# Eight picks of the first head sent ahead, and weights and sums moved around the attention

### What does this kernel compute?

```python
mod = silu(c) @ w_ada + b_ada                         # shift, scale, gate: 6 x 1024
h = rms_norm(x, g_pre_mix) * (1 + sc1) + sh1
p = h @ w_in
conv = silu(layer_norm(depthwise_conv31(glu(p[:, :1024]))))          # 512 channels
att = neighbourhood_attention(q, k, v, k_ctx, v_ctx, rpb)            # 8 heads x 64
x = x + gt1 * rms_norm(concat([conv, att]) @ w_out, g_post_mix)
h = rms_norm(x, g_pre_ffn) * (1 + sc2) + sh2
qh = h @ w_q                                          # 8 heads x 2 halves x 128
s1, i1 = top_k(qh[0] @ keys[0].T, 16)                 # each head, each half
s2, i2 = top_k(qh[1] @ keys[1].T, 16)
top, pos = top_k(s1[:, None] + s2[None, :], 16)
idx = i1 * 128 + i2 at pos                            # 16 of 16384 experts
f = sum(softmax(top) * gelu(h . u_emb[idx]) * v_emb[idx])
x = x + gt2 * rms_norm(f, g_post_ffn)
```

### Which lines change?

It moves three sums of `w_ada` blocks among the last convolution taps, four more around the layer norm, and one behind the first two scores; VectorE now adds fourteen blocks and TensorE two. It has three buffers of turned probabilities in place of two. The output weights are issued with at most two outstanding, and ahead of the gate's vectors. The first head's key scores of one half are made in the middle of the other half's query projection, its search goes half by half, and its 16 picks become two groups of eight, each with indices of its own. Cut to its core:

```diff
+        PROBS = 3
-        probT = qkv.take(2, TT * P)
+        probT = qkv.take(PROBS, TT * P)
...
-        MODS_BEFORE_CENTRED = 2
+        MOD_AT_TAP = {18: 0, 21: 1, 24: 2}
...
-        EARLY = KD + 1
-        ROW_SUMS = NADA - 3
+        EARLY = KD
+        ROW_SUMS = NADA - 2
...
             sp.wait_ge(piece_mm, len(pieces))
-            sp.dma_start(g_post1, io["g_rows"][0]).then_inc(grow_in, 16)
             for k in range(0, KD, 2):
+                if k >= 4:
+                    sp.wait_ge(wout_in[k // 2 - 2], 16)
                 sp.dma_start(w_out[:, k:k + 2], io["w_out"][k * P:(k + 2) * P, :].rearrange("(k p) n -> p k n", p=P))\
                   .then_inc(wout_in[k // 2], 16)
...
+            sp.wait_ge(wout_in[KD // 2 - 2], 16)
+            sp.dma_start(g_post1, io["g_rows"][0]).then_inc(grow_in, 16)
             load_query_weights(0)
+            sp.dma_start(g_post2, io["g_rows"][1]).then_inc(grow_in, 16)
             for m in range(EARLY + ADAS, NADA):
                 load_mod(m)
-                if m == NADA - 2:
+                if m == EARLY + ADAS:
                     load_query_weights(1)
...
             scores(1)
+            turn_probs(0)
             project_v(CA + 2)
-            turn_probs(0)
             turn_probs(1)
...
+            def first_search():
+                pe.wait_ge(wq_in[0], 16)
+                query_terms(0, 0, range(KD)).then_inc(q_mm, 1)
+                query_terms(0, 1, range(KD // 2))
+                pe.wait_ge(keys_in, 16)
+                pe.wait_ge(gate_read, 2)
+                pe.wait_ge(cols_done, 2)
+                key_score(0, 0)
+                query_terms(0, 1, range(KD // 2, KD)).then_inc(q_mm, 1)
+                key_score(0, 1)
...
             def gather(n):
-                if n % TOPK == 0:
-                    pool.wait_ge(idx_done, n // TOPK + 1)
+                if n in (0, EIGHT):
+                    pool.wait_ge(idx_done, n // EIGHT + 1)
+                elif n % TOPK == 0:
+                    pool.wait_ge(idx_done, n // TOPK + 2)
                 if n == 0:
                     pool.wait_ge(col_mm, 1)
+                if n == 7:
+                    pool.wait_ge(gate_read, 4)
...
                 if tap in LO_AT_TAP:
                     split_weights(LO_AT_TAP[tap])
+                if tap in MOD_AT_TAP:
+                    add_mod(MOD_AT_TAP[tap])
...
             channel_sum(conv)
-            for m in range(MODS_BEFORE_CENTRED):
-                add_mod(m)
-            split_weights(len(tiles) - 1)
+            add_mod(3)
...
-            for m in range(MODS_BEFORE_CENTRED, EARLY):
-                if m == 4:
-                    v.wait_ge(sq_done, 1)
-                    channel_sum(conv_sq)
-                add_mod(m)
+            split_weights(len(tiles) - 1)
+            add_mod(4)
+            v.wait_ge(sq_done, 1)
+            channel_sum(conv_sq)
+            add_mod(5)
...
+            add_mod(6)
...
             biased_scores(0)
             biased_scores(1)
+            add_mod(7)
...
+            def route_first():
+                banks_ = [bank(SC_BANKS[s])[:, 0:PK] for s in range(2)]
+                v.wait_ge(s_mm, 1)
+                c.up(nc.vector.max(best[:, 0, 0:8], banks_[0]))
...
+                v.wait_ge(s_mm, 2)
+                c.up(nc.vector.max(best[:, 1, 0:8], banks_[1]))
...
+                candidates()
+                c.up(nc.vector.max_index(at[:, 1, 8:16], best[:, 1, 8:16], rest[:, 1, :]))
+                first_top(0)
+                where_top_eight()
+                for k0 in (0, EIGHT):
+                    if k0:
+                        without_top()
+                        next_top()
+                        where_top()
+                    shifts(k0, EIGHT)
+                    differences(EIGHT)
+                    ranks(EIGHT)
+                    mark(EIGHT)
+                    for s in range(2):
+                        pick(s, EIGHT)
+                    collect(EIGHT)
+                    indices(0, k0, EIGHT)
```

More of the change, by code:

```diff
@@ L159, in build @@
         x_own = sb("x_own", D)
-        g_post2 = sb("g_post2_row", D)
         shift2 = sb("shift2", KD)
@@ L185, in build @@
         g_post1 = wide.take(D)
+        g_post2 = wide.take(D)
         wq_first = wide.take(2, D)
@@ L524, in _ @@
             sp.dma_start(macc[0:1].rearrange("p a n -> p (a n)"), io["b_rows"]).then_inc(brow_in, 16)
+            for i in range(6, 8):
+                load_tile(i)
             for m in range(ADAS):
-                for i in range(6 + 2 * m, 8 + 2 * m):
+                for i in range(8 + 2 * m, 10 + 2 * m):
                     load_tile(i)
                 load_mod(m)
-            for i in range(14, 18):
+            for i in range(16, 18):
                 load_tile(i)
@@ L658, in _ @@
                 project(number[("q", t, OWN0)], 1, i, OWN)
-                if t == 1:
+                if t == 2:
                     pe.wait_ge(conv_summed, 1)
@@ L714, in turn_probs @@
                 if u == 0:
-                    pe.wait_ge(act_read, len(by_act))
+                    pe.wait_ge(act_read, len(by_act) - 1)
                 if u >= 1:
@@ L743, in outputs @@
                         last = nc.tensor.matmul(bank(O_BANK)[HD * j:HD * j + HD, cols], v_sb[rows, b, d0:d0 + HD],
-                                                probT[rows, j, b * P:(b + 1) * P], start=(b == 0), stop=(b == TT - 1))
+                                                probT[rows, u % PROBS, b * P:(b + 1) * P], start=(b == 0), stop=(b == TT - 1))
                 last.then_inc(out_mm, 2)
@@ L750, in mix @@
                     pe.wait_ge(swished, CC)
+                    pe.wait_ge(act_read, len(by_act))
                 if k == 0 and h == 1:
@@ L804, in tokens_of_h2, with query_terms, key_score @@
                 last.then_inc(h2_ps_done, 1)
+            def query_terms(h, s, ks):
+                for k in ks:
+                    if h == 0 and s == 0 and k in h2T_by_act:
+                        pe.wait_ge(h2T_act, h2T_by_act.index(k) + 1)
+                    if h == 0 and s == 0 and k in h2T_by_dve:
+                        pe.wait_ge(h2T_dve, h2T_by_dve.index(k) + 1)
+                    last = nc.tensor.matmul(bank(Q_BANKS[s])[:, 0:P], wq[h][:, s, k * P:(k + 1) * P],
+                                            h2T[:, k, :], start=(k == 0), stop=(k == KD - 1))
+                return last
+            def key_score(h, s):
+                pe.wait_ge(q_out, 2 * h + s + 1)
+                if h >= 1:
+                    pe.wait_ge(s_out, 2 * h + s - 1)
+                nc.tensor.matmul(bank(SC_BANKS[s])[:, 0:PK], qh[:, s, :], keys_sb[:, 2 * h + s, :],
+                                 start=True, stop=True).then_inc(s_mm, 1)
+            def first_search():
[8 more added lines that the diff above has]
+                key_score(0, 1)
             def queries(h):
@@ L809, in queries @@
                 for s in range(2):
[L810 to L820, removed]
+                    pe.wait_ge(q_out, 2 * h + s - 1)
+                    query_terms(h, s, range(KD)).then_inc(q_mm, 1)
             def key_scores(h):
[L823 to L826, removed]
                 for s in range(2):
[L828 to L833, removed]
+                    key_score(h, s)
             def add_rows(b):
@@ L848, in add_rows @@
                     last.then_inc(f_mm, 1)
-            for h in range(3):
+            first_search()
+            tokens_of_h2()
+            for m in range(2, 4):
+                gate_rows(m)
+            for h in range(1, 3):
                 queries(h)
                 key_scores(h)
[L854 to L857, removed]
             for b in range(BATCHES):
@@ L961, in _ @@
                     take(i)
-                if n == number[("q", 2, OWN0)]:
+                if n == number[("v", 3, 0)]:
                     square_conv()
@@ L965, in _ @@
             conv_deviation()
+            swish_conv()
             read_piece(spread)
-            swish_conv()
             def probs(u):
@@ L975, in copy_probs @@
                 act.wait_ge(prob_turned, u + 1)
-                if u >= 2:
-                    act.wait_ge(out_mm, u - 1)
-                nc.scalar.copy(probT[:, u % 2, 0:HALF], banks(PT_BANKS)[:, 0:HALF]).then_inc(pT_act, 1)
+                if u >= PROBS:
+                    act.wait_ge(out_mm, u - PROBS + 1)
+                nc.scalar.copy(probT[:, u % PROBS, 0:HALF], banks(PT_BANKS)[:, 0:HALF]).then_inc(pT_act, 1)
             def copy_out(g):
@@ L993, in _ @@
                     probs(2 * g)
+                if g == 1:
+                    read_piece(spread + 2)
                 copy_probs(2 * g - 1)
@@ L1257, in copy_probs @@
                 v.wait_ge(prob_turned, u + 1)
-                if u >= 2:
-                    v.wait_ge(out_mm, u - 1)
+                if u >= PROBS:
+                    v.wait_ge(out_mm, u - PROBS + 1)
                 full = (TT - 1) * P
                 rows = last_rows(u)
```

(122 more changed lines are left out.)

6 lines of the change are left out of this document (2 added, 4 removed).

### What does the profiler show before the change?

The page is one execution under the profiler, slowest core; times in us unless marked ns, Lnnn a source line. Parts: engine busy times, 40 slices in busy tenths (PEclk is TensorE's granted clock), DMA queues, the critical chain, the costliest instruction groups (busy, mean ns, idle before and its releaser), DMA issues.

```text
span 628.2 us, 6013 instructions; the slowest of 8 cores (619.4 to 628.2 us)
## 1 busy us (share of the span) xinstructions
PE 469.3 (75%) x1892; PEld 234.5 (37%) x1892; DVE 372.1 (59%) x997; ACT 168.7 (27%) x402; POOL 124.4 (20%) x139
## 2 busy tenths in 40 slices
PE   2468899997998667677696687687766777577765
PEld 0037655554555642243252343234322222222322
DVE  0059899987864966555655555555555654444434
ACT  1168542235514121311311311221131121111113
POOL 2000000000000333232232232332323232222200
PEclk9997999999999898898897998888979788988888
DMA  8993988397999699999999999999999999999991
GB/s 226 347 312 118 299 275 251 117 318 278 310 323 336 216 297 345 331 343 343 337 334 343 336 328 347 336 340 332 335 346 340 339 341 340 330 340 340 345 339 71
DMA packets 30289, 191.94 MB, mean 306 GB/s; under 512 B 3313, under 2 KB 3569, under 8 KB 9649
## 3 DMA queue, kind: packets, MB, share of 16 engines
q0 software_dynamic: 18432, 134.23, 62.9%
q1 hardware_dynamic: 11826, 57.34, 28.2%
HBM read 191.03 MB, written 0.52 MB: 305 GB/s over the span
## 4 chain that ended last, share of the span: by engine, by line
DMA 54%; PE 18%; DVE 18%; issue 4%; ACT 3%; SPq 2%; POOL 0%; DVEq 0%; ACTq 0%
DMA ada_reg<-in_peer_uv,idx 44%; PE ps L843 10%; DMA wide_reg<-in_w_in_t 5%; DVE conv_reg L1205 5%; DMA wide_reg<-in_peer_uv,idx 4%; DVE macc L1191 2%; PE ps L758 2%; DMA ada_reg<-in_w_ada 2%; DVE wide_reg L1132 2%; DVE wide_reg L1512 1%; DVE wide_reg L1154 1%; PE ps L818 1%; PE ps L610 1%; SPq L497 1%; PE ps L743 1%
## 5 line engine op out<-in xcount | busy, mean ns | idle before, releaser
L1512 DVE CUSTOM_DVE_ANT_0 wide_reg<-wide_reg,ps 128x1024 f32<-128x1024 f32 x63 | 77.0, 1222 | 86.5 <-DMA wide_reg<-in_peer_uv,idx 86.5
L1108 POOL DMA_INDIRECT ada_reg<-in_peer_uv,idx x52 | 48.9, 940 | 310.6 <-DVE idx L1452 207.2
L1512 DVE CUSTOM_DVE_ANT_0 wide_reg<-ada_reg,ps 128x1024 f32<-128x1024 f32 x52 | 63.5, 1221 | 67.6 <-DMA ada_reg<-in_peer_uv,idx 67.4
L1057 ACT ACTIVATE conv_reg<-conv_reg 128x2 f32<-128x2 f32 (+1 forms) x65 | 13.3, 205 | 292.9 <-DVE conv_reg L1512 292.9
L843 PE MATMUL ps<-ada_reg,conv_reg 128*128 128x512 f32 x112 | 60.2, 687 | 32.3 <-ACT conv_reg L1051 30.9
L843 PE MATMUL ps<-wide_reg,conv_reg 128*128 128x512 f32 x120 | 68.4, 719 | 20.2 <-ACT conv_reg L1051 20.2
L1108 POOL DMA_INDIRECT wide_reg<-in_peer_uv,idx x63 | 59.0, 937 | 113.7 <-PE ps L843 112.3
L843 PE MATMUL ps<-wide_reg 128*128 128x512 f32 x132 | 69.7, 677 | 14.7 <-ACT wide_reg L1051 14.7
L610 PE MATMUL ps<-wide_reg 128*128 128x158 bf16 (+2 forms) x480 | 56.7, 281 | 7.1 <-DVE wide_reg L1154 4.2
L843 PE MATMUL ps<-ada_reg,wide_reg 128*128 128x512 f32 x96 | 44.2, 603 | 15.9 <-ACT wide_reg L1051 15.9
L843 PEld LDWEIGHTS ps<-wide_reg 128*128 128x128 f32 x132 | 28.5, 222 | 56.6 <-issue 34.7
(11 more groups left out here) (206 smaller groups left out, 554.9 us busy)
## 6 DMA issues: line engine op xcount, KB each, us to landing
ada_reg<-in_w_ada SPq DMA_DIRECT2D x20, 1024.0 KB, 9.2
wide_reg<-in_w_in_t SPq DMA_DIRECT2D x20, 512.0 KB, 6.7
wide_reg<-in_w_out SPq DMA_DIRECT2D x4, 1024.0 KB, 14.1
qkv_reg<-in_wq_t SPq DMA_DIRECT2D x4, 1024.0 KB, 22.0
slab_reg<-in_xs SPq DMA_DIRECT2D x6, 512.0 KB, 23.1
qkv_reg<-in_w_ada SPq DMA_DIRECT2D x3, 1024.0 KB, 22.4
slab_reg<-in_wq_t SPq DMA_DIRECT2D x3, 1024.0 KB, 13.2
slab_reg<-in_bias SPq DMA_DIRECT2D x5, 288.0 KB, 8.1
```

Source lines behind the costliest of these rows:

```text
L1057: nc.scalar.activation(gelu[:, cols], dots[:, cols], ACT.Gelu_apprx_tanh).then_inc(gelu_done, 1)
L1108: pool.indirect_dma_start(uv_buf[n % PAIR_BUFS], None, io["peer_uv"], bass.IndirectOffsetOnAxis(ap=idx[:, n:n + 1], axis=0)).then_inc(uv_i ...
L1512: nc.vector.tensor_tensor_reduce(prod, uv_buf[n % PAIR_BUFS][:, 0:D], banks(Y_BANKS), 1.0, 0.0, ALU.mult, ALU.add, dots[:, n:n + 1]).then_ ...
```

### How fast was the old version?

| what | before |
|---|---|
| median of 3 runs | 630.2 us (629.26 to 632.01) |
| the profiled execution | 630.0 us, span 628.2 us |
| spans of the 8 cores | 619.4 to 628.2 us |
| busy share PE, DVE, ACT, POOL | 75%, 59%, 27%, 20% |
| share of the chain that ended last: DMA, PE, DVE | 54%, 18%, 18% |
| DMA bytes of the core | 191.94 MB, of which 134.23 MB are picks |
| TensorE makes the first attention scores (L708) | at 139.96 us, for 1.67 us |
| last attention projection on TensorE before the scores are needed (L610) | at 141.56 us, for 5.35 us |
| SyncE issues the output weights (L545) | from 154.07 us |
| end of the output projection (L758) | at 190.6 us |
| first pick issued (L1108) | at 212.06 us |

### What was predicted before the run?

From first to last gather the kernel was taken as transfer-bound at 334 GB/s. Gathers starting about 7 us sooner (attention 4, search 3) were counted as 5.5 us gained because transfers are conserved: 624.7 us, range 620.5 to 629.

### Faster or slower?

Run time went down by 0.64%.

The changed kernel takes 626.04 us in the median against 629.45 us for the kernel before in runs beside it: ratio 0.9936, 95% interval 0.9917 to 0.9956. The profiled execution took 624.92 us; its slowest core, core 0, has a span of 623.1 us, and the spans lie between 614.9 and 623.1 us.

The account below looks back on a forecast made before the run.

Parts of the forecast that it names:

- The search's 3 us: First head's search: early key scores, eight picks at a time and halved wide steps together save about 3 us.
- the other eight picks: Second group of the first head's picks: come 4 us later, hidden under eight transfers of 3.1 us.
- The attention's gain at the end of the output projection: Scores read about 5 us sooner; with the third probability buffer, 4 us gained at the output projection's end.
- The first pick at about 205 us: Start of the gathers: attention and search together bring the first gather to about 205 instead of 212.06 us.
- counter-case: Output weights and late gate columns idle or delay DMA, output projection waits, weights pile onto gathers: 630 us; slower overall 0.05.
- The conservation of transfers: From 152 us on, 18 MB of weights need about 56 us at 334 GB/s, up to 208 us.
- the idle time of the DMA engines between 202 and 213 us: Stretch around the first gather, 0.65 busy: can absorb about 4 of the 7 us.
- the rest of the 5.5 us: Beyond the absorbed 4 of 7 us, the remainder shares the engines with query weights; 5.5 us gained in all.

Follow-up runs that it names:

- the attention part alone: The changed kernel without its search part, the first head searched as before with 16 indices at once; 627.86 us, ratio 0.9977 against the kernel before.

### Why was the prediction right in direction and too large?

Forecast were 624.7 us, a range of 620.5 to 629 and a gain of 5.5 us; measured were 626.04 us against 629.45, ratio 0.9936 (0.9917 to 0.9956).

**The main cause of the outcome** is how many bytes a core has moved when its transfers become continuous. In the picks' stage every core of every profiled kernel moves 337 to 339 GB/s between 230 and 600 us, so the end follows, but for a neighbour that is through early, from what lies behind it at 230. The slowest core before had 61.4 MB behind it, after the change 62.3 MB; the 0.9 MB are worth 2.7 us at 338 GB/s, most of the gain of 3.4 us. It is shown by an edit that keeps every byte and all work: with 2 MB of gate vectors and query weights issued at about 135 us, into a gap of the DMA engines, and head 1's query weights behind the last gate-column blocks, the kernel took 622.0 us. With those blocks ahead of the query weights but the gap left open, the first pick came as early (201 to 205 us) and the kernel took 625.68 us, no better than the change.

**The search's 3 us: right.** From the second half's first maximum to the first pick it took 9.1 us before and 6.1 us after, and the other eight picks never waited. The search alone, put into the kernel before, gave 626.66 us beside 629.71 (ratio 0.9955), 2.8 us by the ratio. It acts where the slow cores stood idle: on core 5 before, the engines were busy for 0.04 of the time between 210 and 215 us.

**The attention's gain at the end of the output projection: right in mechanism, too small.** 4 us were counted; on the same core, core 0, it ended at 189.0 us before and at 184.1 us after, 4.9 us sooner, and the mean over the eight cores moved by 6.0 us.

**The first pick at about 205 us: the step that failed.** It carried the attention's gain on to the first pick unchanged. On cores 0, 3, 4 and 6 the pick came at 209.0 to 210.7 us. There the last gate-column block landed at 190.2 to 191.1 us, behind output and query weights; on core 0 that was 6.5 us after the output projection. TensorE stood idle for 3.02 us until VectorE had summed an earlier late block and for 0.78 us until the last one was there, and the granted clock then stood at 0.50 from 190 to 200 us, the level of 1.2 GHz. Of the first head's query products, the first 24 of 32 recorded matmuls took 4.94 us there. They took 3.23 us at a granted clock of 1.00 on core 1 of the same execution, where the last block had landed at 185.9 us, and 3.23 us on core 0 with the blocks ahead of the query weights. The Trainium skill, TensorE: Matmul & The Clock Gate, section What's actually happening, names these two levels, 1.2 and 2.4 GHz, for an idle and a busy array; the trace's 0.50 after the wait and 1.00 without it agree. The prediction had late gate columns only in its counter-case, for the loss of the whole gain. With the attention part alone the kernel took 627.86 us (ratio 0.9977), 1.4 us by the ratio. On the slowest core the pick came only 1.5 us sooner than before, 210.57 against 212.06; the rest of the gain shows in the bytes moved by 230 us. That the time fell within 1.3 us of the forecast is therefore in part luck.

**The conservation of transfers: right for the weights, short by one term.** 18 MB of weights were counted to need until 208 us; after the change the engines of core 0 are 0.99 busy from 205 to 210 us and 0.53 from 210 to 215. So both bounds, the block that holds the first pick and the weights in the queue, lay at about 210 us. Loosening one gave, by the medians, 0.4 us (the blocks ahead of the query weights, 625.68) or 1.2 us (2 MB of query weights not loaded, 624.81), both together 4.5 us (621.58). Of the idle time of the DMA engines between 202 and 213 us, about 4 us were to go and 1.9 went (busy share 0.65 on core 5 before, 0.82 on core 0 after); the rest of the 5.5 us was about half of the remaining 3, for which no row was given. The term left out is the gap that the change itself opened. With sums among the taps, three of the `w_ada` blocks are issued from 105 to 118 us, where the kernel before issued nine from 122 to 146. Each later block waits for a sum that frees its buffer in the ring of four (issued at 127.9, 131.9, 134.9, 138.7 and 144.8 us on core 0), and the output weights behind them are not issued before the projections end, at 150.5 us. The DMA share between 130 and 153 us fell from 0.99 on core 5 before to 0.62 on core 0 after (0.96 to 0.99 and 0.62 to 0.72 over the eight cores), 8.7 us of idle in place of 0.2, while between 153 and 230 us the idle time fell from 10.1 to 3.2 us. By the rates, core 0 after had moved 1.52 MB less than core 5 before by 153 us and moved 2.46 MB more from there to 230. Idle time was moved more than it was removed.

**The counter-case** (output weights two at a time and later gate columns leave the engines idle or late, 630 us) came true by half: from 153 to 200 us the engines of core 0 were 0.99 busy and the output projection was not held up, but the gate columns were late.

**What stays open** is some of the size. Moving 2 MB into the gap put 1.9 MB more behind the slowest core at 230 us (64.2 against 62.3), 5.6 us at 338 GB/s, and was worth 4.0 us by the medians and 3.2 by the ratios. Most of the difference is that an uneven finish is partly given back: after the change core 0 was 2.9 MB behind core 1 at 230 us, 8.6 us at 338 GB/s, but finished only 7.2 us after it, as it moved 423 GB/s once core 1 was through; the kernel with the moved bytes has its cores even. An estimate that counts this, from the bytes of both cores of a pair and these two rates, gives a gain of 3.7 us for the change (4.0 measured by the ratio) and 7.9 with the moved bytes (7.2 measured). With the blocks ahead of the query weights it gives 4.4 (3.5 measured): the core furthest behind gained 0.8 MB there, but the two cores of a pair together none (127.0 to 127.9 MB after the change, 126.3 to 127.4 with the blocks ahead). For the attention part alone it gives 0.4 and 1.4 were measured; that last 1 us was not traced further. The bytes stand for one profiled execution of each kernel, the times for several runs.

### What carries over to other kernels?

When a stage streams at a constant rate to the end of the kernel, ask what a change ahead of it does to the bytes already moved, and sum the idle time of the DMA engines over the whole run-up, not only in the wait that was shortened. A consumer made faster empties its ring sooner; if the next loads in the queue wait for a buffer that is freed later, the time comes back as a gap, and loads whose buffers are free belong into it. Two bounds at the same point hide each other, so loosen both in one run before judging either.

### What did the runs show of the hardware?

The transfer rate of a core depends on its neighbour. The last picks of cores 0 and 1 after the change (busy time by stage, core 0 first):

```profile
600.00:603.00 3.00, 2.11 (x5) 0.57 (x3) 1.55 (x3) 0.00 (x0) 0.00 (x0) 1.00 1.02 341
603.00:606.00 3.00, 1.18 (x2) 0.66 (x3) 1.20 (x4) 0.90 (x3) 0.00 (x0) 0.75 0.99 377
606.00:609.00 3.00, 3.00 (x6) 1.23 (x5) 1.75 (x3) 0.00 (x0) 0.00 (x0) 0.68 1.00 423
```

```profile
600.00:603.00 3.00, 0.54 (x2) 0.30 (x3) 1.39 (x3) 0.90 (x3) 0.00 (x0) 1.00 0.99 350
603.00:606.00 3.00, 3.00 (x8) 1.14 (x7) 1.39 (x3) 0.60 (x2) 0.00 (x0) 1.00 0.31 117
606.00:609.00 3.00, 2.52 (x7) 0.98 (x7) 1.39 (x3) 1.18 (x3) 0.00 (x0) 1.00 0.00 0
```

While both move data, core 0 has 341 GB/s; once core 1 is through it has 423 GB/s, with a busy share of 1.00 at either rate. Core 3 reaches 429 GB/s in the same stretch, with core 2 through, and cores 4 and 6 reach 410 and 388, with cores 5 and 7 through. The Trainium skill, HBM Reference, section Specifications (TRN2), says that two cores share a memory domain, with about 358 GB/s each when both stream and about 425 GB/s for one alone; the trace agrees in kind, with 337 to 339, some 6% lower, and 423. So a busy share near 1 does not mean that a core's own engines are the limit, and a core that is late gets a little back when its neighbour is done.
